# Feed-forward turns reordered: norm over tokens on five columns, double-buffered row mixing, two down tiles interleaved, high parts of h on ScalarE

## The chip, the cores and the metric

The kernel runs on one core of one Trainium2 chip. The metric is the device time of one execution in microseconds (us), lower is better. TensorE, VectorE (DVE), ScalarE (ACT), GpSimd (POOL) and SyncE (SP, which here only starts transfers) run side by side and meet through semaphores.

## The reference

One inference step of an encoder of two layers, all in float32. 512 prompt tokens and 8 x 16 streamed tokens are handled together as T = 640 columns; the model width is 1024, that is eight rows of 128 partitions. Per layer:

```python
h = rmsnorm(x, g_mix[l])
qa, ka, va, cq, ckv, kpe, ga, gb = jnp.split(h @ w_in[l], SPLIT_IDX, axis=-1)
...                                   # two attention branches, A and B
x = x + (sigmoid(ga) * oa + sigmoid(gb) * ob) @ w_out[l]
h = rmsnorm(x, g_ffn[l])
x = x + (silu(h @ w_gate[l]) * (h @ w_up[l])) @ w_down[l]     # d_ff = 2816
```

and at the end one more norm. The norm is `x * rsqrt(mean(x * x) + eps) * g`, the mean over the 1024 channels of one token. The change touches the feed-forward of both layers, the residual additions that feed a norm, and the start of the second layer.

## The kernel before

**Layout and precision.** Activations are transposed: a row `xT[:, c, :]` holds 128 channels of all 640 tokens. TensorE multiplies numbers of reduced precision, so every operand is split into a high part (a rounded copy) and a low part (the rest), and every product of blocks is three pairs of factors: high x high, low x high, high x low. With the 640 tokens in two halves of 320 a block of 128 x 128 weights costs six matmuls of 320 columns. ScalarE usually makes the high part of weights (`high`, L753, from `w_raw` into `w_hi`), GpSimd (`low`, L690, and `lows`, L685) or VectorE (L1909) the low part, `w_lo`. There are two buffers of each, used in turn, one weight unit (up to eight blocks) in each. The signal `w_started` tells that TensorE has begun a unit, and a unit's buffer may be rewritten by `high` when the unit after it has begun. A tile is one output row of 128 channels; `acc` has two slots for it in PSUM, and `s_evac` counts the evacuations.

**Norm of the feed-forward.** After each tile of the output projection VectorE's `residual` adds it to `xT`, makes `h_hi` (x times g) and `h_lo`, and adds ScalarE's square to `sum_x`. In `first_pair` TensorE sums `sum_x` over the partitions by multiplying with ones (`reduce_sum`, L1171, result in `psS`, in every partition), before the seventh block of the first lead tile. ScalarE takes the root of all 640 columns (L884) and VectorE the reciprocal (`invert`, L1801), into `rstd`. The rows of h are multiplied without `rstd`, and the factor is applied to the products.

**Lead pairs.** Of the 22 blocks of d_ff, three are done plainly (`FF_LEAD`): six tiles, gate and up in turn, units UNIT_FF to UNIT_FF + 5. Beside them VectorE, GpSimd and ScalarE prepare the operands of a Strassen scheme for the other 19 pairs: for each k of four, `norm` makes two normed rows (L1977: `norm_a`, `norm_b`), `mix_rows` on GpSimd makes four differences of 320 columns from them (L701 to L706, two tiles `mixed_12` and `mixed_34`), and all are split into high (`norm_high`, `mixed_high`) and low parts (`norm_low`, L1985 and L1987; `mixed_low`, L1993 and L1995). Between them stand the lead tiles' own steps: `lead_gate` (first evacuation, L2002), `lead_silu`, `lead_scale` (L2007, by `rstd`), `lead_up` (second evacuation, L2012), `lead_high` and `lead_low` (the activations `act_hi`, `act_lo`, L2017). The order on each engine is written out in its own `lead_pairs`. There is one buffer of each normed and mixed tile.

**Passes.** The 19 pairs and the leads are worked off in passes of `FF_PASSES` blocks. In a pass the pairs are multiplied (`product`, L1497, seven products of 12 matmuls a pair, from sums of weights that GpSimd makes, L722), evacuated and split into `act_hi`, `act_lo` (L1968); then eight down tiles multiply them with one block for each d_ff block (`pair`, L1460) and add to `xT` (L2221). The last block of the pass's activations is waited for (`s_act`) ahead of the last block of each tile. Seven parts of the next pass's first weights are converted in one batch at the fifth tile (`before_pass`). In the last pass of layer 0 `residual` also prepares the second layer's norm and h. Then layer 1 starts (`lead_pair`): its first two tiles, with the blocks of the second three behind those of the first (`LEAD`); GpSimd makes these units' low parts (L685).

Of the kernel before, what the change touches and what calls it, by code (L numbers as in the profile page):

```python
# [28 lines left out]
F32 = mybir.dt.float32  # L29
# [5 lines left out]
P = 128  # L35
# [27 lines left out]
FF_PASSES = [5, 5, 4, 4, 4]  # L63
# [37 lines left out]
LEAD = 3  # L101
# [52 lines left out]
def gate_acc(g):  # L154

    return 1 if g in (GATES_A - 1, GATES - 1) else 0

# [106 lines left out]
def build(nc, io):  # L264
    with ExitStack() as ctx:
# [97 lines left out]
        norm_a, norm_b = at("norm_a", [P, T], F32, A0 + 3 * T * 4), at("norm_b", [P, T], F32, A0 + 4 * T * 4)  # L363
        mixed_12, mixed_34 = (at(f"mixed{n}", [P, T], F32, A0 + (n_act + 3 + n) * T * 4) for n in range(2))
# [88 lines left out]
        s_spread_again, spread_copied = sem("rstd_spread_again"), sem("rstd_copied")  # L453
        s_norm, s_mixed = sem("normed_rows"), sem("mixed_rows")
# [222 lines left out]
        def _(pool):  # L677
# [14 lines left out]
            def mix_rows(l, k):  # L692

                n = (l * KH + k) * 4
                a1, a2 = norm_a[:, 0:HALF], norm_a[:, HALF:T]
                b1, b2 = norm_b[:, 0:HALF], norm_b[:, HALF:T]
# [4 lines left out]
                pool.tensor_tensor(mixed_12[:, 0:HALF], a2, a1, ALU.subtract).then_inc(s_mixed, 1)  # L701
                pool.tensor_tensor(mixed_34[:, 0:HALF], b2, a2, ALU.subtract).then_inc(s_mixed, 1)
                pool.wait_ge(s_mixed, n + 1)
                pool.tensor_tensor(mixed_12[:, HALF:T], b2, mixed_12[:, 0:HALF], ALU.subtract).then_inc(s_mixed, 1)
                pool.wait_ge(s_mixed, n + 3)
                pool.tensor_tensor(mixed_34[:, HALF:T], b1, mixed_12[:, HALF:T], ALU.subtract).then_inc(s_mixed, 1)  # L706

            def sums(l, i):

                now = l * PAIRS + i  # L710
                src = raw[raw_of(i)]
# [29 lines left out]
        def _(act):  # L741
# [32 lines left out]

            def p1_copy(l, i):
# [24 lines left out]
            def norm_high(l, k):  # L800

                act.wait_ge(s_norm, (l * KH + k) * 2 + 1)
                act.activation(b11_hi[:, k, :], norm_a[:, 0:HALF], ACT.Copy).then_inc(s_nhi, 1)
                act.wait_ge(s_norm, (l * KH + k) * 2 + 2)
                act.activation(b2_hi[:, k, :], norm_b[:, :], ACT.Copy).then_inc(s_nhi, 1)
# [1636 lines left out]
```

## Time and profile before

| | |
|---|---|
| time, median of 3 runs | 1886.0 us (1884.24 to 1887.47) |
| the profiled execution | 1885.44 us |
| its span, first to last instruction | 1883.7 us |
| mean granted clock of TensorE | 0.987 of full speed |
| TensorE / VectorE / ScalarE / GpSimd busy | 95% / 59% / 37% / 28% |
| feed-forward of layer 0, of layer 1 | from 477.15, from 1408.57 us |

Times of the profile are from the span's start. A matmul's recorded length includes its way through the array, so matmuls overlap by 0.16 us in the records, and a recorded gap of TensorE is that much shorter than what it loses. PEclk is the share of full clock that was granted to TensorE in a stretch.

### The profile page before, as it was taken

The page shows a single profiled execution, that of the slowest core. Times are in us where ns is not written, and L with a number is a line of the kernel's source. Part 1 is how long each engine was busy: PE and PEld are TensorE (multiplying, and loading weights), DVE is VectorE, ACT ScalarE, POOL GpSimd, SP SyncE. Part 2 cuts the span into 40 slices and gives each one's busy share as a digit, 9 for nine tenths or more (in the row PEclk, how much of TensorE's full clock was granted, in tenths as well). Part 3 has the DMA queues.
Part 4 walks back from the last instruction along what each step waited for, and adds up shares of the span by engine and source line. Part 5 has one row for each costly group of instructions (what it writes and reads, how often), then busy time and mean ns, then how long its engine had stood idle before and what let it go on. Part 6 is the DMA issues. An engine that isn't in the chain of part 4 may idle for free.

```text
span 1883.7 us, 31342 instructions
## 1 busy us (share of the span) xinstructions
PE 1782.7 (95%) x12078; PEld 1703.1 (90%) x12078; DVE 1106.5 (59%) x1686; ACT 689.1 (37%) x1389; POOL 534.1 (28%) x301
## 2 busy tenths in 40 slices
PE   6999999999899999999889999999997999999997
PEld 6898887999889999999889888779997999999997
DVE  4564455476674746556736543545766757556565
ACT  4244345412332423334321543453123334233344
POOL 1322321233442422323023223112335322323130
PEclk9999999999999999999999999999999999999999
DMA  5223522442113131222221235134421222212212
GB/s 186 86 72 113 143 73 84 136 162 78 47 64 114 48 109 58 100 68 68 68 79 68 78 118 129 55 117 142 141 71 56 80 88 74 95 62 73 91 55 90
DMA packets 63787, 171.24 MB, mean 91 GB/s; under 512 B 8120, under 2 KB 13912, under 8 KB 63512
## 3 DMA queue, kind: packets, MB, share of 16 engines
q1 hardware_dynamic: 62808, 167.73, 27.3%
q10 hardware_dynamic: 864, 1.97, 0.3%
q8 instruction: 73, 1.20, 0.3%
q14 instruction: 42, 0.34, 0.1%
HBM read 151.03 MB, written 19.43 MB: 90 GB/s over the span
## 4 chain that ended last, share of the span: by engine, by line
PE 79%; DVE 7%; ACT 4%; issue 3%; POOL 3%; DMA 2%; SPq 1%; POOLq 0%; DVEq 0%; ACTq 0%
PE acc L1460 31%; PE acc L1319 11%; PE acc L1497 11%; PE psU L1497 9%; PE psS L1497 4%; PE psU L1270 1%; PE psU L1284 1%; PE acc L1249 1%; POOL w_lo L685 1%; DMA w_raw<-in_w 1%; PE acc L1409 1%; PE psU L1299 1%; DVE s_lo L1919 1%; DVE a_lo L1919 1%; ACT pT L927 1%
## 5 line engine op out<-in xcount | busy, mean ns | idle before, releaser
L685 POOL TENSOR_TENSOR w_lo<-w_raw,w_hi 128x1024 fp32r<-128x1024 f32 x102 | 249.6, 2447 | 752.4 <-ACT w_hi L753 752.4
L753 ACT ACTIVATE w_hi<-w_raw 128x1024 fp32r<-128x1024 f32 (+2 forms) x190 | 169.8, 894 | 446.3 <-PE acc L1460 399.0
L722 POOL TENSOR_TENSOR s_raw<-w_raw 128x512 f32<-128x512 f32 x76 | 111.5, 1467 | 475.0 <-DMA w_raw<-in_w_pairs 355.2
L1460 PE MATMUL acc<-act_hi,w_hi 128*128 128x320 f32 x696 | 160.7, 312 | 16.4 <-DVE act_lo L1968 11.8
L1460 PE MATMUL acc<-act_hi,w_lo 128*128 128x320 f32 x696 | 158.6, 309 | 0.0
L1460 PE MATMUL acc<-act_lo,w_hi 128*128 128x320 f32 x696 | 158.6, 309 | 0.0
L2221 DVE TENSOR_TENSOR xT<-acc,xT 128x640 f32<-128x640 f32 x88 | 72.4, 823 | 141.8 <-PE acc L1460 141.7
L1319 PE MATMUL acc<-h_hi,w_hi 128*128 128x320 f32 x512 | 137.2, 349 | 1.2 <-DVE gate L1893 1.2
L1919 DVE TENSOR_TENSOR s_lo<-s_raw,s_hi 128x512 fp32r<-128x512 f32 x152 | 113.0, 758 | 41.6 <-ACT s_hi L773 41.4
L1460 PEld LDWEIGHTS acc<-act_hi,w_hi 128*128 128x128 f32 x696 | 115.6, 188 | 21.5 <-DVE act_lo L1968 14.5
L1460 PE MATMUL acc<-h_hi,w_hi 128*128 128x320 f32 x448 | 109.6, 327 | 25.9 <-POOL w_lo L690 11.0
L773 ACT ACTIVATE s_hi<-s_raw 128x512 fp32r<-128x512 f32 x152 | 94.1, 624 | 77.2 <-PE acc L1497 49.5
L1919 DVE TENSOR_TENSOR a_lo<-w_raw,a_hi 128x512 fp32r<-128x512 f32 x114 | 109.9, 964 | 19.2 <-ACT a_hi L773 19.0
L1319 PE MATMUL acc<-h_hi,w_lo 128*128 128x320 f32 x512 | 116.5, 309 | 0.0
L1319 PE MATMUL acc<-h_lo,w_hi 128*128 128x320 f32 x512 | 116.4, 308 | 0.0
L1460 PEld LDWEIGHTS acc<-act_hi,w_lo 128*128 128x128 f32 x696 | 116.3, 188 | 0.0
L1460 PEld LDWEIGHTS acc<-act_lo,w_hi 128*128 128x128 f32 x696 | 116.3, 188 | 0.0
L1460 PE MATMUL acc<-h_lo,w_hi 128*128 128x320 f32 x448 | 106.1, 319 | 0.0
L1460 PEld LDWEIGHTS acc<-h_hi,w_hi 128*128 128x128 f32 x448 | 78.8, 198 | 30.1 <-POOL w_lo L690 12.1
L1460 PE MATMUL acc<-h_hi,w_lo 128*128 128x320 f32 x448 | 105.8, 319 | 0.0
L927 ACT ACTIVATE pT<-psU 128x256 f32<-128x256 f32 (+6 forms) x128 | 50.3, 406 | 147.3 <-PE psU L1270 84.8
L1319 PEld LDWEIGHTS acc<-h_hi,w_hi 128*128 128x128 f32 x512 | 84.7, 188 | 21.5 <-issue 10.7
(336 smaller groups left out, 4745.3 us busy)
## 6 DMA issues: line engine op xcount, KB each, us to landing
w_raw<-in_w SPq DMA_DIRECT2D x112, 512.0 KB, 3.5
w_raw<-in_w_pairs SPq DMA_DIRECT2D x76, 512.0 KB, 3.8
w_raw<-in_w SPq DMA_DIRECT2D x48, 256.0 KB, 2.6
gates<-gate SPq DMA_DIRECT2D x32, 320.0 KB, 2.2
tmp<-gates SPq DMA_DIRECT2D x32, 320.0 KB, 3.2
w_raw<-in_w SPq DMA_DIRECT2D x32, 320.0 KB, 2.8
cb_t<-in_cb_t SPq DMA_DIRECT2D x16, 256.0 KB, 3.1
cb_v<-in_cb_v SPq DMA_DIRECT2D x16, 256.0 KB, 2.8
```

Source lines behind the costliest of these rows:

```text
L685: pool.tensor_tensor(w_lo[:, s, :], w_raw[:, s, :], w_hi[:, s, :], ALU.subtract).then_inc(s_w_lo, 1)
L722: pool.tensor_tensor(part_raw[o][:, :], x, y, op).then_inc(s_sum, 1)
L753: act.activation(w_hi[:, slot, 0:cols], w_raw[:, slot, 0:cols], ACT.Copy).then_inc(s_w_hi, 1)
L773: act.activation(part_hi[o][:, :], part_source(i, o), ACT.Copy).then_inc(s_part_hi, 1)
L927: last = act.activation(pT[0:rows, j % 2, cols], psT[0:rows, cols], ACT.Copy)
L1249: last = pe.matmul(score_bank(j)[:, 0:(t + 1) * P], qB[0:QK_B, h, t * P:(t + 1) * P], kB[:, h, 0:(t + 1) * P], start=True, stop=True, skip ...
L1270: last = pe.transpose(psT[:, i * P:(i + 1) * P], probs[:, s, i * P:(i + 1) * P], ident[:, :])
L1319: last = pe.matmul(acc[:, gate_acc(g), half, 0:HALF], w, x[:, k, half * HALF:(half + 1) * HALF], start=s0, stop=s1)
L1460: last = pe.matmul(acc[:, m % 2, half, 0:HALF], w, x[:, half * HALF:(half + 1) * HALF], start=s0, stop=s1)
L1497: last = pe.matmul(out, w, x[:, k, cols], start=fresh and s0, stop=s1, skip_group_check=True)
L1919: dve.tensor_tensor(part_lo[o][:, :], part_source(i, o), part_hi[o][:, :], ALU.subtract).then_inc(s_part_lo, 1)
L2221: then(evac, dve.tensor_tensor(two(xT[:, c, :]), acc2(m), two(xT[:, c, :]), ALU.add), alone=g is None and c == KD - 1)
```

## The change

- **Norm on five columns.** TensorE sums each token's squares into one column of five (`token_sums`: 128 tokens in the partitions of each), one block earlier in the first lead tile. Root and reciprocal work on 128 x 5. VectorE spreads the result along a diagonal (`lead_diag`), and TensorE multiplies it with ones, which puts `rstd` of all 640 tokens in `psS`, at the start of the second lead tile. ScalarE copies it to `rstd`; the norm reads `psS`.
- **Mixing double-buffered.** There are two of each normed and mixed tile, and the turns of lead pairs are put in another order on VectorE, ScalarE and GpSimd. ScalarE converts unit UNIT_FF + 2 right after the copy of `rstd`, and GpSimd makes the last lead unit's low part after the last mixing.
- **Down tiles 0 and 1 of each pass interleaved** (`first_down`): all blocks but the last of both, then the last of both. The passes have 5, 4, 4, 4, 5 blocks instead of 5, 5, 4, 4, 4.
- **`before_pass`** converts its seven parts over four tiles.
- **`h_hi`** of the residuals that feed a norm is made by ScalarE (`next_high`) ahead of the square; in the last pass of layer 0 VectorE makes the next unit's low part right after the addition.
- **Layer 1's first two tiles** run one after the other.

```diff
-FF_PASSES = [5, 5, 4, 4, 4]
+FF_PASSES = [5, 4, 4, 4, 5]
...
+LOW_ORDER = [(0, 0), (1, 0), (0, 2), (2, 0), (1, 2), (3, 0), (2, 2), (3, 2)]
...
 # GpSimd
             def mix_rows(l, k):
...
                 pool.wait_ge(s_norm, (l * KH + k) * 2 + 2)
+                if k >= 2:
+                    pool.wait_ge(s_nlo, nlo_count(l, k - 2, 4))
                 if n:
-                    pool.wait_ge(s_nlo, n)
                     pool.wait_ge(s_mixed, n)
...
-                for k in range(KH):
+                for k in range(KH - 1):
                     low(l * UNITS + (UNIT_FF + 2 + k))
                     mix_rows(l, k)
+                mix_rows(l, KH - 1)
+                low(l * UNITS + (UNIT_FF + KH + 1))
...
 # ScalarE
+            def next_high(n, c):
+                act.activation(h_hi[:, c, :], xT[:, c, :], ACT.Copy, scale=g_norm[:, n, c:c + 1]).then_inc(s_hhi, 1)
...
+            def lead_root(l):
+                act.wait_ge(s_warm, l * 4 + 3)
+                act.activation(warm[:, :], eps[:, :], ACT.Sqrt).then_inc(s_warm, 1)
+                act.wait_ge(stat_done, l * 4 + 4)
+                sqt.fire(act.activation(rstd5[:, :], psU[:, 1, 0:T // P], ACT.Sqrt, bias=eps[:, 0:1], scale=1.0 / D_MODEL))
+                act.wait_ge(s_lead_spread, l + 1)
+                act.activation(two(rstd[:, :]), psS[:, :, 0:HALF], ACT.Copy).then_inc(s_lead_copied, 1)
+                high(l, UNIT_FF + 2)
...
+                norm_high(l, 0)
+                lead_silu(l, 0)
+                norm_high(l, 1)
+                high(l, UNIT_FF + 3)
+                mixed_high(l, 0)
+                lead_high(l, 0)
+                norm_high(l, 2)
+                high(l, UNIT_FF + 4)
+                lead_silu(l, 1)
+                mixed_high(l, 1)
+                norm_high(l, 3)
+                high(l, UNIT_FF + 5)
+                lead_high(l, 1)
+                mixed_high(l, 2)
+                mixed_high(l, 3)
...
+            def before_pass(l, p, c):
+                for o in {2: (A11, S2), 3: (A12, S3), 4: (S1, A22), 5: (S4,)}.get(c, ()):
+                    part_high(l, pass_pairs(p)[0], o)
...
+                    next_high(l * 2 + 1, c)
                     sqr.fire(act.activation(sum_x[:, :] if c == 0 else sq[:, c % 2, :], xT[:, c, :], ACT.Square))
...
 # TensorE
-                        if s == 0 and k == KD - 2:
+                        if s == 0 and k == KD - 3:
                             pe.wait_ge(s_xsum, sums)
-                            reduce_sum(sum_x, psS)
+                            token_sums(sum_x, 0, T // P, True, True).then_inc(stat_done, 1)
+                        if s == 1 and k == 0:
+                            pe.wait_ge(s_lead_diag, l + 1)
+                            for half in range(2):
+                                last = pe.matmul(psS[:, half, 0:HALF], ones[:, :], lead_diag[:, half * HALF:(half + 1) * HALF],
+                                                 start=True, stop=True)
+                            last.then_inc(s_lead_spread, 1)
...
-                for k in range(KD + LEAD):
+                lag = LEAD if l == 0 else KD
+                for k in range(KD + lag):
...
+            def first_down(l, unit, tile_, n, seen):
+                u, m = l * UNITS + unit, l * TILES + tile_
+                wait_alone(pe, s_act, seen - 1)
+                for s in range(2):
+                    unit_ready(u + s)
+                    tile_free(m + s)
+                    for k in range(n - 1):
+                        last = down_block(s, k, False)
+                    if s == 0:
+                        last.then_inc(w_started, 1)
+                pe.wait_ge(s_act, seen)
+                down_block(0, n - 1, True).then_inc(acc_full, 1)
+                wait_alone(pe, acc_full, m + 1)
+                down_block(1, n - 1, True, True).then_inc(acc_full, 1)
...
 # VectorE
-                    if l or k:
-                        dve.wait_ge(s_nlo, (l * KH + k) * 4)
-                        dve.wait_ge(s_mixed, (l * KH + k) * 4)
+                    if k >= 2:
+                        dve.wait_ge(s_nlo, nlo_count(l, k - 2, 2))
+                        dve.wait_ge(s_mixed, (l * KH + k - 1) * 4)
                     row = k + n * KH
-                    dve.scalar_tensor_tensor(dst[:, :], xT[:, row, :], g_norm[:, l * 2 + 1, row:row + 1], rstd[:, :],
+                    dve.scalar_tensor_tensor(two(dst[:, :]), two(xT[:, row, :]), g_norm[:, l * 2 + 1, row:row + 1], psS[:, :, 0:HALF],
                                              ALU.mult, ALU.mult).then_inc(s_norm, 1)
...
+            def lead_root(l):
+                dve.wait_ge(s_sqrt, l * 4 + 4)
+                then(chain, dve.reciprocal(rstd5[:, :], rstd5[:, :]))
+                dve.tensor_tensor(free3(lead_diag[:, :]), ident[:, :].unsqueeze(1).to_broadcast([P, T // P, P]),
+                                  rstd5[:, :].unsqueeze(2).to_broadcast([P, T // P, P]), ALU.mult).then_inc(s_lead_diag, 1)
+                dve.wait_ge(s_lead_copied, l + 1)
...
+                norm(l, 0)
+                lead_gate(l, 0)
+                norm_low(l, 0)
+                norm(l, 1)
+                norm_low(l, 1)
+                lead_scale(l, 0)
+                lead_up(l, 0)
+                lead_low(l, 0)
+                mixed_low(l, 0)
+                norm(l, 2)
+                norm_low(l, 2)
+                lead_gate(l, 1)
+                mixed_low(l, 1)
+                norm(l, 3)
+                norm_low(l, 3)
+                lead_scale(l, 1)
+                lead_up(l, 1)
+                lead_low(l, 1)
+                mixed_low(l, 2)
+                mixed_low(l, 3)
                 lead_gate(l, FF_LEAD - 1)
...
-                    then(chain, dve.tensor_scalar(h_hi[:, c, :], xT[:, c, :], g, None, ALU.mult))
+                    if weights is not None:
+                        low(l, *weights)
                     if c > 0:
                         add_square(l, k_sq, c, sum_x, xsum if c == KD - 1 else chain)
+                    dve.wait_ge(s_hhi, seen)
                     then(hr, dve.scalar_tensor_tensor(h_lo[:, c, :], xT[:, c, :], g, h_hi[:, c, :], ALU.mult, ALU.subtract))
```

## Rows read from the trace of the kernel before

**Rows 1.** The page: busy time of the engines; transfers of a pair's weights, to landing.
```profile
PE 1782.7 (95%) x12078; PEld 1703.1 (90%) x12078; DVE 1106.5 (59%) x1686; ACT 689.1 (37%) x1389; POOL 534.1 (28%) x301
...
w_raw<-in_w_pairs SPq DMA_DIRECT2D x76, 512.0 KB, 3.8
```

**Rows 2.** Waits of TensorE in the whole span: total us, times, longest.
```profile
PE acc L1460 <- DVE act_lo L1968: 11.8, 10, 1.5
PE acc L1460 <- POOL w_lo L690: 11.0, 4, 4.0
...
PE acc L1460 <- DVE half_p L2012: 7.7, 4, 3.3
PE acc L1460 <- DVE w_lo L1909: 4.6, 9, 0.7
```

**Rows 3.** Stretches: length, busy time of the five, PEclk, DMA share, GB/s.
```profile
core 0: us, PE busy (x) PEld busy (x) DVE busy (x) ACT busy (x) POOL busy (x), PEclk, DMA share, GB/s
477.15:548.46 71.31, 59.07 (x354) 57.28 (x353) 53.41 (x51) 30.94 (x45) 41.25 (x29) 0.90 0.19 61
569.00:620.00 51.00, 51.00 (x348) 51.00 (x349) 26.59 (x35) 14.86 (x26) 16.50 (x12) 1.00 0.32 105
...
505.34:516.66 11.32, 7.27 (x49) 7.01 (x49) 7.88 (x10) 4.89 (x7) 5.18 (x5) 0.94 0.05 18
516.66:527.28 10.62, 9.79 (x49) 9.56 (x49) 7.06 (x6) 3.75 (x6) 7.99 (x7) 0.74 0.28 95
1408.57:1479.50 70.93, 59.10 (x355) 57.32 (x353) 54.71 (x51) 30.93 (x45) 41.42 (x29) 0.90 0.18 62
1468.47:1479.50 11.03, 9.03 (x62) 8.83 (x61) 10.93 (x13) 7.37 (x14) 5.89 (x4) 1.00 0.45 157
942.87:963.66 20.79, 17.10 (x97) 16.57 (x97) 4.59 (x6) 3.51 (x5) 5.43 (x2) 0.84 0.17 51
826.00:860.00 34.00, 32.11 (x218) 31.58 (x216) 18.04 (x25) 9.06 (x16) 7.11 (x6) 1.00 0.39 129
```

**Rows 4.** Timelines of GpSimd and VectorE in layer 0's lead: start, length, idle before.
```profile
492.27 2.40 POOL L690 TENSOR_TENSOR w_lo<-w_raw,w_hi 128x1024 fp32r<-128x1024 f32 x1 [11.16 <-ACT w_hi L753]
494.63 0.86 POOL L701 TENSOR_TENSOR mixed<-norm_a 128x320 f32<-128x320 f32 x1
...
499.89 3.03 POOL L690 TENSOR_TENSOR w_lo<-w_raw,w_hi 128x1024 fp32r<-128x1024 f32 x1 [1.80 <-ACT w_hi L753]
...
500.56 3.04 DVE L1977 SCALAR_TENSOR_TENSOR norm_b<-xT,g_norm,rstd 128x640 f32<-128x640 f32 x1
```

**Rows 5.** Groups at the kernel's end (1865 to 1884): busy, mean ns, idle before.
```profile
L2263 DVE TENSOR_TENSOR xT<-xT,psS 128x640 f32<-128x640 f32 x6 | 4.5, 813 | 1.4 <-PE psS L1707 1.4
...
L1707 PE MATMUL psS<-diag,ones 128*128 128x320 f32 x4 | 1.3, 458 | 1.4 <-DVE diag L2257 1.4
...
L1692 PE MATMUL psU<-ones,sum_x 128*128 128x1 f32 x10 | 1.2, 242 | 0.0
```

**Rows 6.** Layer 0's last pass: VectorE's timeline, waits (912 to 964); ScalarE's L1135.
```profile
920.95 0.81 DVE L2221 TENSOR_TENSOR xT<-acc,xT 128x640 f32<-128x640 f32 x1
921.80 0.55 DVE L2225 TENSOR_SCALAR h_hi<-xT,g_norm 128x640 fp32r<-128x640 f32 x1
...
925.35 0.82 DVE L2221 TENSOR_TENSOR xT<-acc,xT 128x640 f32<-128x640 f32 x1
...
PE acc L1460 <- DVE w_lo L1909: 3.2, 5, 0.7
...
L1135 ACT ACTIVATE xT<-xT,g_norm x7: 816/817/817, 1845.7 to 1866.9; 128x640 f32<-128x640 f32 x7
```

**Rows 7.** Timelines of VectorE, TensorE and ScalarE at a pass start.
```profile
910.32 0.68 DVE L1909 TENSOR_TENSOR w_lo<-w_raw,w_hi 128x512 fp32r<-128x512 f32 x1
911.28 0.82 DVE L1968 TENSOR_TENSOR act_lo<-four,act_hi 128x640 fp32r<-128x640 f32 x1 [0.27 <-ACT act_hi L798]
...
913.14 0.46 PE L1460 MATMUL acc<-act_hi,w_hi 128*128 128x320 f32 x2
...
913.55 0.63 ACT L753 ACTIVATE w_hi<-w_raw 128x512 fp32r<-128x512 f32 x1 [2.37 <-PE acc L1460]
```

More of the change, by code:

```diff
@@ L1378, in pair, with token_sums @@
                     passes(tile_ + s, s, [(k, hi[:, k, :], lo[:, k, :]) for k in range(n_k)], True, last_wait)
+            def token_sums(src, first, last_, start, stop):
+                for j in range(first, last_):
+                    out = pe.matmul(psU[:, 1, j:j + 1], src[:, j * P:(j + 1) * P], ones[:, 0:1], start=start and j == first,
+                                    stop=stop, skip_group_check=True)
+                return out
             def first_pair(l, unit, tile_, h_seen, sums):
@@ L1465, in passes, with down_block @@
                 last.then_inc(acc_full, 1)
+            def down_block(s, k, final, fires=False):
+                whi, wlo = w_hi[:, s, k * P:(k + 1) * P], w_lo[:, s, k * P:(k + 1) * P]
+                for w, x, s0, s1 in ((whi, act_hi, k == 0, False), (whi, act_lo, False, False), (wlo, act_hi, False, final)):
+                    for half in range(2):
+                        last = pe.matmul(acc[:, s, half, 0:HALF], w, x[:, k, half * HALF:(half + 1) * HALF], start=s0, stop=s1)
+                        if fires:
+                            last.then_inc(w_started, 1)
+                            fires = False
+                return last
+            def first_down(l, unit, tile_, n, seen):
[7 more added lines that the diff above has]
+                    if s == 0:
+                        last.then_inc(w_started, 1)
+                pe.wait_ge(s_act, seen)
+                down_block(0, n - 1, True).then_inc(acc_full, 1)
+                wait_alone(pe, acc_full, m + 1)
+                down_block(1, n - 1, True, True).then_inc(acc_full, 1)
             products = [0]
@@ L1681, in _ @@
                     seen = l * (D_FF // P) + sum(FF_PASSES[:p + 1])
-                    wait_alone(pe, s_act, seen - 1)
+                    first_down(l, unit, tile_, n, seen)
                     whole = p < len(FF_PASSES) - 1 or l < DEPTH - 1
-                    with pe.Fori(0, KD // 2 - (0 if whole else 1)) as i:
-                        pair(l, i, unit, tile_, act_hi, act_lo, n, (s_act, seen))
+                    with pe.Fori(0, KD // 2 - (1 if whole else 2)) as i:
+                        pair(l, i, unit + 2, tile_ + 2, act_hi, act_lo, n)
                     if not whole:
                         last_tiles(l, unit + KD - 2, tile_ + KD - 2, n)
-            def token_sums(src, first, last_, start, stop):
-                for j in range(first, last_):
-                    out = pe.matmul(psU[:, 1, j:j + 1], src[:, j * P:(j + 1) * P], ones[:, 0:1], start=start and j == first,
-                                    stop=stop, skip_group_check=True)
-                return out
             pe.wait_ge(s_final_add, KD - 2)
@@ L2019, in lead_pairs @@
             def lead_pairs(l):
-                for t in range(FF_LEAD - 1):
-                    norm(l, 2 * t)
-                    lead_gate(l, t)
-                    norm_low(l, 2 * t)
-                    mixed_low(l, 2 * t)
-                    norm(l, 2 * t + 1)
-                    lead_scale(l, t)
-                    lead_up(l, t)
-                    lead_low(l, t)
-                    norm_low(l, 2 * t + 1)
-                    mixed_low(l, 2 * t + 1)
+                norm(l, 0)
[18 more added lines that the diff above has]
+                mixed_low(l, 3)
                 lead_gate(l, FF_LEAD - 1)
@@ L2217, in _, with residual @@
                         sig[name].leave(KD // 2)
-                def residual(c, m, k_sq, g):
+                def residual(c, m, k_sq, g, seen=None, weights=None):
                     fill(l, m)
```

103 lines of the change are left out of this document (50 added, 53 removed).

## Prediction, made before the run

> **What bounds the kernel now.** I read the page first: TensorE is busy 95% of the span [rows 1], so only its idle time and its slow time can be won. The list of waits of TensorE says where it idles in the feed-forward: for down projections' last block (`act_lo`), for the low parts of the lead tiles' weights (GpSimd, L690), for `lead_up`'s evacuation (`half_p`) and for low parts made on VectorE (L1909) [rows 2]. The table of stretches then gives prices [rows 3]. A clean stretch runs 348 matmuls in 51.00 us, 0.1466 us each, so a block of six is 0.88 us and a tile of 48 is 7.04. From here on "tile 0" to "tile 5" are the six lead tiles (three gate/up pairs), and in the steps of the lead every instant is given in us after tile 0 starts (477.15 in layer 0, 1408.57 in layer 1).
>
> From tile 0 to the first product of the second pair, layer 0 takes 71.31 us and layer 1 70.93 [rows 3]. Six tiles, the sum over partitions (four matmuls, 0.95 by my estimate: the 1.3 of L1707 less its way through the array [rows 5]) and five products of 12 matmuls need 42.2 + 0.95 + 8.8 = 52 us, so 19 us a layer are lost there. Part is idleness, part is clock: after 4.05 us of waiting (11.32 - 7.27) tile 4 had a granted clock of 0.74, a mix of the levels 2.4 and 1.2 GHz, and took 9.79 us busy where tile 3 took 7.27 [rows 3]. At the layer boundary two tiles take 20.79 instead of 14.1, clock 0.84.
>
> What keeps the lead late is not TensorE but VectorE and GpSimd on the same operands. `norm_b` (two inputs in SBUF) took 3.04 us while GpSimd's `w_lo` ran, and that `w_lo` took 3.03 instead of 2.40 since it had waited for `norm_a` [rows 4]. So the two take turns, whole instructions long. But `xT<-xT,psS`, one input in PSUM, kept 813 ns in all six, with GpSimd multiplying beside it [rows 5].
>
> **The lead, step by step.** Prices: about 0.75 for a VectorE operation of 640 columns and 0.82 for a mixing step (its 0.86 less the overlap), 2.4 for `w_lo` [rows 4], 0.8 for 640 columns on ScalarE and, from 0.63 for 512, an estimate of 1.0 for a `w_hi` of 1024 [rows 6, 7].
> - Norm: the five-column sums are ten loads and matmuls, about 1.2 us [rows 5], in place of the 0.95. They stand a block earlier (after five blocks, 4.4), where `sum_x` is ready at about 4.7, so 0.3 is waited. Root, reciprocal and `diag` need 1.4, the idle time that the same steps cost at the end of the kernel [rows 5], hidden by the three blocks (2.6) that follow. The spread costs 0.95 more of TensorE between tiles 0 and 1, so tile 1 ends at 16.6, 1.2 later than by the old count. The spread's 1.3 from 8.6, then ScalarE's copy: norm rows 0 start at 10.7; the long reciprocal is gone, but the spread waits for tile 0's end.
> - ScalarE's `w_hi` of tile 2 stands behind that copy, done at 11.7, GpSimd's `w_lo` at 14.1: no wait for tile 2 at 16.6.
> - VectorE norms rows 0 and evacuates gate 0 until 13.2, then makes the two low parts in turns with mixing 0, and norms rows 1 from PSUM, free of GpSimd, until 17.8. ScalarE's high parts and `w_hi` of tile 3 end at 19.6, GpSimd's `w_lo` runs from 19.8 (behind a low part) to 22.2, the activation's scaling (SBUF) behind it to 23, `lead_up` to 23.8: tile 3 starts at 23.8 (28.2 before [rows 3]).
> - ScalarE's `act_hi` is there at 24.6. `lead_low` and two mixed low parts, in turns with two steps of mixing 1, take VectorE to 28.4, norm rows 2 to 30. Only then, after the high part (0.8), can ScalarE make `w_hi` of tile 4 (31.8), GpSimd `w_lo` (34.2). Tile 3 ends at 30.9: 3.3 us of waiting stay, against 4.05.
> - Tile 5's `w_lo` now stands behind mixing 2 and 3. From 34.2: eight steps (6.6), 0.2 of their own waits, the six VectorE operations between them (4.2), `w_lo` 2.4: 47.4 against 50.1 before. TensorE has waited some 4 us again, so I charge tile 5 the 2.5 (9.79 - 7.27) of a fallen clock less a little, 2.2: it ends at 56.6.
> - Behind it VectorE sets the pace (pair 0's second half can be loaded only when tile 5's `w_lo` frees its buffer, lands 3.8 later [rows 1], at 51.2, and its four sums end near 57, as before ahead of use): in layer 1, where the first product followed almost at once, 11.03 us passed from tile 5's end to the second pair's first product, though five products are 8.8 [rows 3]. I take 10.4, as the first low part is made earlier: 67.0 against 71.1. **4.1 a layer, 8.2 in all.** Bounds: no gain, if the turns of the two engines fall the other way at two `w_lo` (2 us) and the clock costs more; 9.5 a layer, if the clock never falls and scaling goes ahead of `w_lo`.
>
> **The layer boundary.** Layer 1 now runs unit 0 whole and then unit 1, so unit 1's low part is wanted 7.04 us later instead of 2.6. Two tiles take 14.1 where they took 20.79: 6.7. But the last `w_lo` can queue behind VectorE's last `h_lo`: residual 1.2 late because `sum_x` met GpSimd's earlier `w_lo`, high parts, square and `w_hi` (0.8 + 0.7 + 1.0), then `h_lo` and 2.4, at about 7.7. I charge 0.7: **6.0**, between 4 and 6.7.
>
> **Layer 0's last pass.** A tile took 4.40 us there (920.95 to 925.35), set by VectorE: of which `h_hi` is 0.55 [rows 6], while four blocks are 3.5. Now there are five blocks (4.40), taken from the second pass, where TensorE is the bound and 7.04 us vanish, and `h_hi` is gone from VectorE. ScalarE does some 0.75 + 0.82 + 0.75 a tile. VectorE's chain, from 0.3 after the tile's end, reaches 4.5, and the next residual is due at 4.7. So the tile is TensorE's, and of its waits there (3.2 in five [rows 6], plus 0.16 of drain each) nothing is left: **4.0**, between 2 and 4.5.
>
> Here a rule of the Trainium skill speaks against the change: "ScalarE: Activation LUTs", section "Rules for kernel authors", gives multiplications to VectorE. The rows agree on the price, 817 ns on ScalarE for a scaled copy [rows 6] against 0.55. By that rule `h_hi` would stay, a VectorE tile would be 4.40 + 0.13 for the wider `w_lo`, and 0.13 in six tiles, 0.8 us, would be the whole difference.
>
> **The starts of the passes.** They read as the gain of the change, and I make them a loss. Before, TensorE did a tile's blocks but the last and waited for `act_lo`, 1.53 with four blocks (six passes) and 0.65 with five (four), in all 11.8; in four of the passes 0.35 came later behind a batch of seven parts (4.6 less the 3.2 of the last pass [rows 2, 6]). With drain that is 15.5 us. Interleaving covers `act_lo`, but for four blocks the second unit's `w_lo` is made last but one, at 911.0, where TensorE, which waited 1.53 + 0.16 until `act_lo` was there at 912.1, wants it at 910.4: 0.6 [rows 7]. Then, both weight buffers stay in use until tile 0's last block is over, and only the first matmul of tile 1's last block lets ScalarE convert unit 2. That takes 0.4 to its start (913.14 to 913.55), `w_hi` 0.75 (0.63 at four blocks), `w_lo` 0.82 (0.68) and 0.1 of signals [rows 6, 7], 2.1 (1.8), against 0.88 of cover: 1.2 or 0.9. TensorE's wait for its own tile 0 costs 0.3. Sum 1.53 with five blocks (four passes), 1.84 with four (six), 17.2 in all against 15.5. **+1.7**, from -1 to +6. Spreading the seven parts over four tiles costs nothing: two conversions, `w_hi`, `w_lo` and the residual stay under a tile's 3.5 on each engine; without that cover the 0.35 would return.
>
> **Sum.** -8.2 - 6.0 - 4.0 + 1.7 = -16.5. The profiled execution took 1885.4 us (span 1883.7): 1868.9. The runs' median is 0.6 above it: **1869.5 us**, with its own range of 1863 to 1876. A change under 0.2% (3.8 us) can't be told from none.
>
> **Rivals.**
> - *The clock stays up in the lead* and the turns fall well: tile 5 ends at 54.4 or earlier, another 4 to 5 a layer, 1860. For it: tile 3 also came after a wait (one of the four for `half_p` [rows 2]) and took 7.27 [rows 3]. Against: the forecast's waits are of the size that cost tile 4 its clock. 0.16.
> - *The lead gains nothing*: the two engines are saturated, and reordering only moves which tile waits. Then 1886.0 - 10 + 1.7, 1878. For it: both layers lost the same 19 us [rows 3]. Against: eight norms, 6.5 us, leave the shared turns. 0.15.
> - *Slower: the clock falls at the pass starts.* Three short waits in 4 us replace one. If each of ten starts drew a slow stretch of 2.2 as tile 5 does, that is 22 against 16.5: 1891. It decides from 1.7 a start. Against: a stretch with such a start (826 to 860) kept 1.00 [rows 3]. "TensorE: Matmul & The Clock Gate" of the Trainium skill, section "A second HAM failure mode: psum-queue depth-cycling", describes such short idleness between groups making the clock oscillate; this trace does not show it. 0.05.
> - *No change*: lead nothing, and the boundary's `w_lo` late again in the new order, with starts at +6: 1884. 0.04.
>
> **Numbers.** My forecast 0.60. The range 1858 to 1880 holds it, nearly all of the first two rivals, and leaves out the last two. Faster 0.91, same 0.04, slower 0.05.
>
> **What would show it.** Right: no wait at tile 2, one of 3 us at tile 4 and of 3 to 5 at tile 5, both for `w_lo`; norms of 0.8 to 0.9; a tile of 4.4 in layer 0's last pass without waits; two back-to-back tiles at the boundary with clock 1.00; at each pass start a new wait at tile 2, about 1 us, for `w_lo` L1909. Wrong: norms still blocked by GpSimd, tile 5 not waiting (then the lead gains far more), no wait at tile 2 of the passes (2 us better per layer or more).

## The result, and the profile after

| | before | after |
|---|---|---|
| time, median of 18 runs each | 1886.15 us | 1890.95 us (1887.67 to 1894.84) |
| ratio, 95% interval | | 1.0024 (1.0017 to 1.0031) |
| span of the profiled execution | 1883.7 us | 1887.4 us |
| granted clock of TensorE | 0.987 | 0.989 |

The change made the kernel slower, by 0.24%. The forecast of 1869.5 us and its whole range were wrong: instead of a gain of 16.5 us there is a loss of 4.8, 21 us from the forecast.

The page's busy times and the list of TensorE's waits of the changed kernel answer to [rows 1, 2] (`L1517` is `pair`, `L1529` is `down_block`):

```profile
PE 1785.2 (95%) x12098; PEld 1704.1 (90%) x12098; DVE 1084.3 (57%) x1664; ACT 705.3 (37%) x1415; POOL 534.5 (28%) x301
...
PE acc L1529 <- DVE w_lo L1986: 16.3, 10, 1.8
PE acc L1517 <- POOL w_lo L708: 13.5, 4, 5.1
...
PE acc L1517 <- DVE w_lo L1986: 12.8, 10, 1.7
```

The waits for `act_lo` (11.8 in ten) and for `half_p` (7.7) are gone. In their place stand two waits of ten each for `w_lo` made on VectorE, 29.1 us: one before tile 1's matmuls (`L1529`), one before tile 2's (`L1517`). There are ten passes in the two layers, so each pass start now has both.

The stretches of after, in the columns of [rows 3]: layer 0's lead, its tile 4, the wait and tile 5, the two boundary tiles, layer 1's lead; then layer 0 and layer 1 from the second pair's first product on (to the end of the boundary and of the kernel); last, 3.4 us of a pass start.

```profile
core 0: us, PE busy (x) PEld busy (x) DVE busy (x) ACT busy (x) POOL busy (x), PEclk, DMA share, GB/s
476.95:541.27 64.32, 55.99 (x364) 54.57 (x363) 50.67 (x50) 29.94 (x46) 40.70 (x28) 0.95 0.20 69
...
510.22:517.52 7.30, 7.30 (x48) 7.03 (x48) 6.96 (x8) 2.35 (x4) 7.05 (x6) 1.00 0.21 72
517.52:531.51 13.99, 8.87 (x48) 8.87 (x49) 11.12 (x9) 4.50 (x7) 10.51 (x8) 0.76 0.11 37
942.25:957.12 14.87, 14.34 (x99) 14.07 (x97) 3.73 (x5) 4.07 (x5) 5.48 (x2) 1.00 0.30 103
1400.60:1466.50 65.90, 58.13 (x365) 56.71 (x363) 50.91 (x51) 31.05 (x47) 41.78 (x29) 0.92 0.20 67
...
541.27:957.28 416.01, 400.50 (x2690) 395.97 (x2691) 247.87 (x333) 147.89 (x258) 111.27 (x73) 1.00 0.23 76
...
1466.50:1887.40 420.90, 395.42 (x2620) 389.47 (x2620) 242.37 (x333) 145.77 (x257) 104.45 (x71) 0.98 0.23 75
...
564.03:567.45 3.42, 3.42 (x15) 3.42 (x14) 0.00 (x0) 0.00 (x0) 0.01 (x1) 0.50 0.69 244
```

Against [rows 3] the leads are shorter by 7.0 and 5.0 us and the two boundary tiles by 5.9 (20.79 to 14.87), about as forecast or better. Layer 1 from the second pair on took 404.2 us before and takes 420.9: there, where little but the pass starts changed, 16.7 us are lost. The pass start shows how. Three timelines of the first pass's start (TensorE, ScalarE, VectorE; start, length, idle before):

```profile
560.69 0.46 PE L1529 MATMUL acc<-act_hi,w_lo 128*128 128x320 f32 x2
562.90 0.56 PE L1529 MATMUL acc<-act_hi,w_hi 128*128 128x320 f32 x2 [1.74 <-DVE w_lo L1986]
563.29 0.46 PE L1529 MATMUL acc<-act_lo,w_hi 128*128 128x320 f32 x2
...
564.81 0.73 PE L1529 MATMUL acc<-act_hi,w_lo 128*128 128x320 f32 x2
565.35 0.74 PE L1529 MATMUL acc<-act_hi,w_hi 128*128 128x320 f32 x2
...
572.10 0.42 PE L1517 MATMUL acc<-act_hi,w_hi 128*128 128x320 f32 x1 [1.73 <-DVE w_lo L1986]
...
558.63 0.47 ACT L821 ACTIVATE four<-four 128x320 f32<-128x320 f32 x1 [4.57 <-DVE four L2030]
561.25 0.74 ACT L777 ACTIVATE w_hi<-w_raw 128x640 fp32r<-128x640 f32 x1 [2.15 <-PE acc L1529]
...
569.73 0.74 ACT L777 ACTIVATE w_hi<-w_raw 128x640 fp32r<-128x640 f32 x1 [7.12 <-PE acc L1529]
...
562.02 0.82 DVE L1986 TENSOR_TENSOR w_lo<-w_raw,w_hi 128x640 fp32r<-128x640 f32 x1 [1.96 <-ACT w_hi L777]
...
570.57 1.47 DVE L1986 TENSOR_TENSOR w_lo<-w_raw,w_hi 128x640 fp32r<-128x640 f32 x1 [0.61 <-ACT w_hi L777]
```

TensorE ends tile 0's four blocks at 561.15 and stands still for tile 1's weights. ScalarE had nothing to do from 559.10 on: its `w_hi` for tile 1 waited 2.15 us, for TensorE. In `first_down` the signal `w_started` for tile 0's unit is put on the last matmul of its n - 1 blocks (`if s == 0: last.then_inc(w_started, 1)` behind the loop), and `high` waits for it before it rewrites the other buffer. So the conversion, `w_hi` and then `w_lo`, begins just when TensorE wants its product. Unit 2 takes tile 0's weight buffer, which is free only when tile 0's last block is over; so its conversion (569.73 to 572.04) is covered by tile 1's last block alone, 0.88 us: the second wait. And at 564 matmuls come 0.265 us apart instead of 0.147: the granted clock is 0.50, 1.2 GHz, for 3.4 us.

### The profile page after: what moved, and what is told of

Same layout as the page of the kernel before. It is cut to its first block, busy times and chain, and to the rows that moved or that the text cites. A ratio compares the mean times of both kernels' runs of the same rounds, so it can differ in the third digit from the quotient of the medians.

```text
span 1887.4 us, 31384 instructions
## 1 busy us (share of the span) xinstructions
PE 1785.2 (95%) x12098; PEld 1704.1 (90%) x12098; DVE 1084.3 (57%) x1664; ACT 705.3 (37%) x1415; POOL 534.5 (28%) x301
## 4 chain that ended last, share of the span: by engine, by line
PE 84%; ACT 4%; POOL 4%; DVE 3%; issue 3%; DMA 2%; SPq 1%; POOLq 0%; ACTq 0%; DVEq 0%
PE acc L1517 32%; PE acc L1362 12%; PE acc L1581 11%; PE psU L1581 9%; PE acc L1529 4%; PE psS L1581 4%; PE psU L1313 1%; PE psU L1327 1%; POOL w_lo L708 1%; ACT w_hi L777 1%; DVE w_lo L1986 1%; PE acc L1292 1%; PE psU L1342 1%; DMA w_raw<-in_w 1%; ACT pT L969 1%
## 5 line engine op out<-in xcount | busy, mean ns | idle before, releaser
L1517 PE MATMUL acc<-act_hi,w_hi 128*128 128x320 f32 x518 | 119.0, 311 | 12.8 <-DVE w_lo L1986 12.8
L1517 PE MATMUL acc<-h_hi,w_hi 128*128 128x320 f32 x448 | 107.4, 322 | 19.9 <-POOL w_lo L708 13.5
L1517 PE MATMUL acc<-act_lo,w_hi 128*128 128x320 f32 x518 | 118.0, 309 | 0.0
L1517 PE MATMUL acc<-act_hi,w_lo 128*128 128x320 f32 x518 | 118.0, 309 | 0.0
L1517 PE MATMUL acc<-h_hi,w_lo 128*128 128x320 f32 x448 | 104.8, 316 | 0.0
L1517 PE MATMUL acc<-h_lo,w_hi 128*128 128x320 f32 x448 | 104.7, 316 | 0.0
L1517 PEld LDWEIGHTS acc<-act_hi,w_hi 128*128 128x128 f32 x518 | 86.1, 188 | 15.4 <-DVE w_lo L1986 15.4
L1517 PEld LDWEIGHTS acc<-h_hi,w_hi 128*128 128x128 f32 x448 | 77.7, 195 | 23.0 <-POOL w_lo L708 14.5
L1517 PEld LDWEIGHTS acc<-act_hi,w_lo 128*128 128x128 f32 x518 | 86.5, 188 | 0.0
L1517 PEld LDWEIGHTS acc<-act_lo,w_hi 128*128 128x128 f32 x518 | 86.5, 188 | 0.0
```

What stands on the lines that cost most here:

```text
L1517: last = pe.matmul(acc[:, m % 2, half, 0:HALF], w, x[:, half * HALF:(half + 1) * HALF], start=s0, stop=s1)
```

## The experiments

**Theory A**: the loss is the two conversions at each pass start, the first exposed by the late signal and the second by too short a cover; everything else in the change gains about what was forecast. **Rivals**: the clock alone, falling at these starts whatever their waits; or other parts, ScalarE's longer list of work above all. Where an expectation numbers its own theories, its letters are its own.

The ratios carry intervals of 0.16 to 0.28% to either side, 3 to 5 us. Single edits are therefore read from stretches, which repeat better: layer 1 after its lead, where all kernels below but the interleaved ones do nearly the same, measured 404.01 to 404.20 us in eight of them and 405.09 in one, where a wait of 1 us fell just behind the first product instead of ahead of it. The leads repeat less well: in the seven kernels whose lead is that of the change they took 63.88 to 65.46 us in layer 0 and 65.15 to 66.20 in layer 1. The table gives the lengths by the traces: layer 0's lead, the rest of it to the end of the boundary, the attention stages of layer 1 (where the change touches only who makes `h_hi`), its lead, its rest.

| kernel | lead 0 | rest 0 | attention 1 | lead 1 | rest 1 |
|---|---|---|---|---|---|
| before | 71.31 | 415.00 | 445.11 | 70.93 | 404.20 |
| after | 64.32 | 416.01 | 443.32 | 65.90 | 420.90 |
| early_signal | 64.18 | 407.65 | 445.26 | 66.01 | 408.79 |
| one_after_other | 64.17 | 403.00 | 446.23 | 66.09 | 404.12 |
| interleave_alone | 70.94 | 429.90 | 442.57 | 70.90 | 417.01 |
| short_interleave | 65.46 | 400.43 | 441.67 | 65.15 | 399.40 |
| norm_from_sbuf | 66.82 | 402.96 | 445.12 | 67.71 | 404.19 |
| lag_three | 65.27 | 408.88 | 445.82 | 66.20 | 404.12 |
| passes_before | 63.88 | 405.71 | 445.60 | 66.20 | 404.11 |
| low_before_mix | 63.83 | 402.95 | 444.91 | 63.84 | 404.08 |
| one_after_other_again | 64.15 | 402.92 | 445.02 | 65.30 | 404.11 |
| h_hi_vector | 64.28 | 402.16 | 444.61 | 63.82 | 405.09 |
| h_hi_vector_passes | 65.35 | 405.16 | 445.10 | 64.16 | 404.01 |
| short_low_first | 63.80 | 399.05 | 443.06 | 63.80 | 397.70 |

**early_signal**: the changed kernel with the signal on tile 0's first matmul.

```diff
-                        last = down_block(s, k, False)
-                    if s == 0:
-                        last.then_inc(w_started, 1)
+                        down_block(s, k, False, s == 0 and k == 0)
```

> The changed kernel, but the first matmul of tile 0 tells that its unit has begun, as before the change; the interleaving stays. Theory A (the loss sits in the interleaved starts: the second unit's conversion is let go only when all blocks of tile 0 but the last are done, and unit 2's when one block is left): the first wait of each start falls from 1.5 to 1.8 to 0.6 with four blocks and about 0 with five, the wait at tile 2 stays at 1.0 to 1.7; 13 us of waits and some of the slow clock go, 1871 to 1878 us. Theory B (the clock: several waits in a few us make it fall, whatever their length): the waits shrink but the clock still falls, 1880 to 1886. Theory C (the loss is not in the interleaving but in ScalarE's longer turns, with the high parts of h on it and the parts of the next pass spread): the waits for low parts stay, 1888 to 1892.

1871.29 us, 0.9914 (0.9896 to 0.9932) of before, about 20 us less than the changed kernel. Its waits of TensorE, two stretches (the rest of layer 0; the same pass start as above) and two lines of ScalarE there:

```profile
PE acc L1517 <- DVE w_lo L1984: 13.0, 10, 1.8
...
PE acc L1529 <- DVE w_lo L1984: 2.6, 6, 0.4
...
542.09:949.74 407.65, 398.53 (x2690) 394.46 (x2691) 248.75 (x333) 147.95 (x258) 111.32 (x73) 1.00 0.23 78
...
558.30:571.12 12.82, 10.92 (x73) 10.42 (x73) 6.65 (x8) 3.32 (x5) 5.03 (x4) 1.00 0.35 128
...
559.44 0.47 ACT L821 ACTIVATE four<-four 128x320 f32<-128x320 f32 x1 [4.57 <-DVE four L2028]
559.82 0.73 ACT L777 ACTIVATE w_hi<-w_raw 128x640 fp32r<-128x640 f32 x1
```

ScalarE's conversion follows the step before it at once. Unit 1's wait falls from 16.3 to 2.6 (six passes with four blocks, 0.44 each), unit 2's stays at 13.0, and no pass start has a fallen clock: in the pass start above it is 1.00. So the clock does not fall at these starts whatever their waits, against the first rival: with the long first waits gone it stayed up.

**one_after_other**: the changed kernel with tiles 0 and 1 run by the old `pair`.

```diff
-                    first_down(l, unit, tile_, n, seen)
+                    wait_alone(pe, s_act, seen - 1)
...
-                    with pe.Fori(0, KD // 2 - (1 if whole else 2)) as i:
-                        pair(l, i, unit + 2, tile_ + 2, act_hi, act_lo, n)
+                    with pe.Fori(0, KD // 2 - (0 if whole else 1)) as i:
+                        pair(l, i, unit, tile_, act_hi, act_lo, n, (s_act, seen))
```

> The changed kernel with the down tiles one after the other again, each waiting for the last activation before its last block, as before the change; all else stays. Theory A: the starts lose the 15.5 us that they lost before, instead of the 43 that I read in the changed kernel (30.6 recorded, 0.16 for each of 30 waits, some 7.5 of slow clock): 1860 to 1868 us. Theory B: no slow clock at the starts, the same number. Theory C: the starts lose little less, waits for low parts on VectorE stay above 15 us in sum, 1880 to 1892.

1863.15 us, 0.9871 (0.9854 to 0.9889). Its pass starts are those of before, with the waits for `act_lo` [rows 2]:

```profile
PE acc L1517 <- DVE act_lo L2045: 11.8, 10, 1.5
```

Everything in the change but the interleaving is worth 1.3%, and even with the early signal the interleaving costs 4.7 us in each layer's rest.

**interleave_alone**: the kernel before with `first_down` alone.

> The kernel before with the interleaved first two down tiles and nothing else of the change (passes of 5, 5, 4, 4, 4). Theory A: 20 us of waits more, 1902 to 1912 us with the slow clock that they draw. Theory C: it gains or loses under 4 us, 1882 to 1890. What I wrote before the run (1.7 us lost) would be 1888.

1913.09 us, 1.0148 (1.0123 to 1.0172), 1 us above the expected range. The rests are longer than before by 14.9 and 12.8, together 27.7, with nothing of ScalarE's new work in the kernel: against the second rival. The waits of TensorE in layer 0's rest have the same two groups (11.5 here includes the last pass and the batch of seven parts, as before the change):

```profile
PE acc L1460 <- DVE w_lo L1936: 11.5, 11, 2.1
PE acc L1472 <- DVE w_lo L1936: 8.0, 5, 1.7
```

The clock fell at three of its ten starts. Two had a first wait of 1.75 us, but two others with 1.75 kept 1.00; at the third the first wait was 1.50, and the fall came behind the second, of 1.88 (TensorE's timeline and the stretch):

```profile
931.20 0.56 PE L1460 MATMUL acc<-act_hi,w_hi 128*128 128x320 f32 x2 [1.88 <-DVE w_lo L1936]
...
931.50:936.00 4.50, 4.50 (x22) 4.50 (x21) 3.33 (x5) 1.26 (x2) 0.00 (x0) 0.62 0.18 58
```

**short_interleave**: the early signal, and only two blocks of tile 1 ahead of tile 0's last block, the rest of tile 1 behind it, so that two or three blocks cover unit 2 instead of one; unit 1 is converted ahead of the last evacuations, and TensorE's wait for the end of tile 0 is gone.

```diff
 # TensorE, first_down
+                for k in range(n - 1):
+                    down_block(0, k, False, k == 0)
...
+                for k in range(2):
+                    down_block(1, k, False)
+                pe.wait_ge(s_act, seen)
+                down_block(0, n - 1, True).then_inc(acc_full, 1)
+                for k in range(2, n):
+                    last = down_block(1, k, k == n - 1, k == 2)
+                last.then_inc(acc_full, 1)
...
 # ScalarE; VectorE's low part moves ahead of times in the same way
-                silu_second(l, pairs[-1])
                 high(l, UNIT_DOWN + KD * p + 1, cols=n * P)
+                silu_second(l, pairs[-1])
```

> The changed kernel with a shorter interleaving: tile 0's blocks but the last, the signal at its first matmul; two blocks of tile 1; tile 0's last block; then the other two or three blocks of tile 1, whose first matmul lets unit 2 be converted. ScalarE and VectorE convert the second unit ahead of the last pair's silu and product. Theory A: act_lo is covered by two blocks (1.76), unit 2's conversion (1.8 to 2.1) by two or three (1.76 or 2.64): each start loses 0 to 0.4, 1848 to 1858 us. Theory B: short waits may still draw a slow clock. Theory C: no better than the kernel with one tile after the other.

1850.53 us, 0.9806 (0.9787 to 0.9825): faster than both kernels. The waits of TensorE in layer 0's rest and that stretch:

```profile
PE acc L1517 <- DVE w_lo L1988: 2.3, 4, 0.9
...
542.05:942.48 400.43, 397.62 (x2690) 396.01 (x2691) 249.46 (x333) 147.42 (x256) 110.12 (x72) 1.00 0.23 79
```

Here the interleaving does what it could do: `act_lo` covered, unit 1 in time, and of unit 2's waits 0.27 to 0.96 left in six starts. It is worth 2.6 us in layer 0 and 4.7 in layer 1 over tiles one after the other. In layer 0 this stretch began with a fallen clock behind the lead's last wait (0.72 over its first 6 us), which cost about 1.4; without it short_low_first below is 4.0 ahead there.

The next four change one thing each in one_after_other, the base from here on.

**norm_from_sbuf**: `psS[:, :, 0:HALF]` in `norm` becomes `two(rstd[:, :])`, the same numbers in SBUF.

> The kernel with its down tiles one after the other (1863.15 us, ratio 0.9871 to before), and in it only the norm's third operand changed: rstd in SBUF instead of the same values in psS. Theory A (the lead gains because the norms leave the turns with GpSimd): of eight norms a layer four or more meet GpSimd again and take 1.6 to 3 us instead of 0.8, and the lead loses 3 to 6 us a layer: 1868 to 1874. Theory B (the lead gains by the new order and the second buffers alone): within 3 us of 1863.

1867.12 us, 0.9900 (0.9873 to 0.9927), just under theory A's range and outside B's. Only the leads grew, by 2.65 and 1.6 (2.4 against the repeat). VectorE's timeline here, and in the changed kernel at the same step:

```profile
494.31 1.50 DVE L2055 SCALAR_TENSOR_TENSOR norm_a<-xT,g_norm,rstd 128x640 f32<-128x640 f32 x1
495.73 1.50 DVE L2055 SCALAR_TENSOR_TENSOR norm_b<-xT,g_norm,rstd 128x640 f32<-128x640 f32 x1
```

```profile
492.60 0.87 DVE L2055 SCALAR_TENSOR_TENSOR norm_a<-xT,g_norm,psS 128x640 f32<-128x640 f32 x1
493.39 0.87 DVE L2055 SCALAR_TENSOR_TENSOR norm_b<-xT,g_norm,psS 128x640 f32<-128x640 f32 x1
```

With two inputs in SBUF a norm takes turns with GpSimd's mixing, 1.48 to 1.50 us in six of eight of a layer; with one in PSUM all eight take 0.87 or 0.88. The Trainium skill ("SBUF — State Buffer", "Who interferes with whom") says the same of a VectorE instruction with two SBUF inputs beside a GpSimd instruction that reads SBUF; this trace agrees, 1.50 against 0.87.

**lag_three**: `lag = LEAD` in both layers.

> The same base (1863.15, ratio 0.9871), and in it only layer 1's first two tiles interleaved with a lag of three blocks, as before. Theory A (running them one after the other gave 6.0 to 6.7 us): 1869 to 1870.5. Theory B (the boundary was shortened by the low parts being made earlier, whatever the order of blocks): 1863 to 1865.

1868.85 us, 0.9910 (0.9885 to 0.9935): theory A, 0.15 us under its range. Layer 0's rest grew by 5.9 (its lead's 1.1 lies within the spread above), of which one wait is 4.0 (waits of TensorE at the boundary):

```profile
PE acc L1465 <- POOL w_lo L703: 4.0, 1, 4.0
```

**passes_before**: `FF_PASSES` as before, 5, 5, 4, 4, 4.

> The same base (1863.15, ratio 0.9871), and in it only the passes of 5, 5, 4, 4, 4 blocks instead of 5, 4, 4, 4, 5. Theory A (a tile of layer 0's last pass needs its fifth block to cover VectorE's or ScalarE's chain of some 4.4 us): layer 0's last pass loses most of 4.0 us, 1866 to 1868, less or more by what layer 1's last pass does with four blocks. Theory B (taking h_hi off VectorE was enough): within 1.5 us of 1863.

1864.45 us, 0.9883 (0.9855 to 0.9910). The time lies at the upper end of theory B's range, the stretch is clearer: layer 0's rest grew by 2.7, less than theory A's 4.0 and more than B's 1.5. Only one wait of 0.35 of it lies between the last pass's tiles; most lies at the two boundary tiles, which wait for GpSimd's low parts, 0.99 and 1.09 against the one wait of 0.55 in the base:

```profile
PE acc L1465 <- POOL w_lo L703: 2.1, 2, 1.1
```

**low_before_mix**: GpSimd makes the last lead unit's low part ahead of the last four mixing steps.

> The same base (1863.15, ratio 0.9871), and in it only GpSimd's order: the last lead unit's low part ahead of the last four mixing steps, as before the change. Theory A (lead tile 5's wait for that low part is the largest left, and what comes behind has room): 2 to 4 us a layer less, 1856 to 1860. Theory B (behind tile 5 VectorE's low parts of the last mixed rows set the pace, so the wait only moves): 1861 to 1866.

1859.20 us, 0.9865 (0.9838 to 0.9891). The time lies in A's range, its cause does not: the leads went from 64.17 and 66.09 (65.30 in the repeat) to 63.83 and 63.84 only, in layer 0 hardly out of the spread, although the clock stayed at 1.00 through both leads (0.95 and 0.92 in the base). Waits of TensorE in layer 0's lead, its stretch, and the part of it behind tile 5:

```profile
PE acc L1515 <- POOL w_lo L708: 2.4, 1, 2.4
PE acc L1515 <- DVE half_p L2096: 2.2, 1, 2.2
PE acc L1579 <- DVE s_lo L1994: 1.4, 1, 1.4
PE acc L1579 <- DVE a_lo L1994: 1.4, 1, 1.4
...
478.19:542.02 63.83, 54.66 (x364) 52.85 (x363) 53.21 (x51) 31.29 (x47) 42.72 (x29) 1.00 0.20 69
...
528.03:542.02 13.99, 9.53 (x62) 8.83 (x61) 13.85 (x14) 7.89 (x14) 9.78 (x7) 1.00 0.36 122
```

Tile 5's wait fell from 3.8 to 2.2 and is now for VectorE's evacuation; what it gave came back as waits of the products for low parts. Behind tile 5 VectorE sets the pace (busy 13.85 of 13.99 us), as theory B has it, and a higher clock only buys more idleness.

The base ran once more, beside the last three kernels.

> The base of the single edits once more (the change with its down tiles one after the other; 0.9871 to before when it first ran), so that the two kernels below stand beside it on one chip. Every theory: 0.986 to 0.988 of before.

1861.29 us, 0.9873 (0.9856 to 0.9890), as expected.

**h_hi_vector**: in the base, ScalarE's two `next_high` and VectorE's wait for them taken out, and `then(chain, dve.tensor_scalar(h_hi[:, c, :], xT[:, c, :], g, None, ALU.mult))` put back behind the addition.

> The base with h's high parts in both residuals back on VectorE, ScalarE making none, the passes kept at 5, 4, 4, 4, 5. Theory A (the fifth block covers VectorE's tile whoever makes h_hi; the move itself is worth 0.13 us a tile): 0 to 1.5 us more than the base. Theory B (the move to ScalarE is what freed the last pass and the out projection): 3 us more or above.

1858.90 us, 0.9865 (0.9848 to 0.9881). Neither theory: it is no slower. Layer 0's rest is 0.8 shorter, and 0.7 of it is the boundary, where TensorE no longer waits 0.55 for GpSimd's `w_lo` behind a late chain.

**h_hi_vector_passes**: the same with the passes of before.

> The same with the passes back at 5, 5, 4, 4, 4 as well, so that layer 0's last pass stands as before the change but for the order of its low parts. Theory A (either part alone frees the pass, the two together are worth the forecast 4.0): 3 to 5 us more than the base. Theory B (the passes of 5, 4, 4, 4, 5 were worth some 2 us and the move of h_hi nothing more): 2 to 2.5 us more.

1862.96 us, 0.9881 (0.9864 to 0.9897), 1.7 us above the base. Layer 0's rest is 405.16, 2.2 above the base, which is theory B's number. But not all of it is the passes': the first 6 us of this stretch had a clock of 0.72, where the base (the second row) kept 1.00:

```profile
543.87:549.87 6.00, 6.00 (x30) 6.00 (x31) 4.24 (x6) 1.56 (x3) 1.00 (x1) 0.72 0.01 3
542.45:548.45 6.00, 5.99 (x39) 5.73 (x40) 5.66 (x8) 2.71 (x5) 2.71 (x2) 1.00 0.01 3
```

It did nine matmuls fewer in them, a loss of about 1.4 us that has nothing to do with the passes. So the fifth block is worth 2.7 with `h_hi` on ScalarE, and about 1.6 of the 3.0 between the two kernels with `h_hi` on VectorE. Neither theory is shown.

**short_low_first**: short_interleave and low_before_mix together.

> The best order of the pass starts so far (interleaved with two blocks of cover, 0.9806 to before) with GpSimd's low part of the last lead unit ahead of the last mixing. If the low clock is what tile 5's wait costs beside its idleness, the clock holds through the lead and 3 to 4 us go: 1844 to 1848, 0.978 to 0.979 of before. If the products behind wait for all that tile 5 gains: within 1.5 us of 1850.5.

1846.75 us, 0.9801 (0.9784 to 0.9819), within the first range and the fastest kernel here. By the traces the leads are 1.7 and 1.4 shorter than short_interleave's; by the times the two can't be told apart. The clock of the leads was 0.97, not 1.00.

## Why the prediction was wrong

**The failed step** is "The starts of the passes": forecast +1.7, measured about +30 (the two rests of after against one_after_other, 836.9 to 807.1, whose starts still are those of before). Of the 15.5 us that it charged to the old starts 2.0 were waits for the batch of seven parts, which `before_pass` takes away; without them its own number is +3.7. The sign that it named, a new wait of about 1 us at tile 2 of each pass, came true; the larger wait, at tile 1, it did not foresee. Terms, for ten starts:

- Unit 1's `w_lo`: forecast 0.6 in six passes, measured 1.5 to 1.8 in all ten, 16.3. The step took the instant 911.0 [rows 7] from the trace of before, where the first matmul of tile 0 set ScalarE free. The change moved that signal to the last matmul of tile 0's n - 1 blocks, in two lines of the diff that the step did not follow. early_signal puts the signal back and takes 13.7 of the 16.3.
- Unit 2's `w_lo`: the mechanism was right ("both weight buffers stay in use"), the size low: 12.8 recorded, 15.4 lost, against 10.2 (four of 1.2, six of 0.9). In two of the four starts with five blocks the `w_lo` took 1.47 and 1.44 where 0.82 was charged.
- The clock: forecast 0. In four of ten starts 3.4 us ran at 0.50, with matmuls 0.265 apart instead of 0.147: 1.5 each, 6.1. This is a part of the rival with the fallen clock, at 1.5 in four starts in place of 2.2 in ten, and by itself it would not have decided; that the rival's 1891 is the measured time is luck. The Trainium skill ("TensorE: Matmul & The Clock Gate", "A second HAM failure mode: psum-queue depth-cycling") tells of the clock swinging with short idleness between groups; here it fell behind four of the five first waits of 1.74 to 1.78, and behind none of the shorter ones. Interleave_alone shows that the length of the first wait alone does not decide it; what does stays open.
- What a wait costs beyond its recorded idle time: 0.16 of drain and 0.10 of a slow first pair of matmuls (562.90 to 563.29 where 0.29 is usual), for thirty waits 7.8. The thirty are the first, the second and, between them, TensorE's wait for the end of its own tile 0, 0.15 recorded. The forecast's terms are times lost, with the drain in them and without the 0.10; so, like for like, unit 1 lost 18.9 against 3.6 and the wait for tile 0 4.1 against 3.0.

Together 16.3 + 12.8 + 1.5 (the waits for tile 0) + 7.8 + 6.1 = 44.5; the old starts, 11.8 + 10 x 0.26 = 14.4. The difference, 30.1, is the 29.8 measured.

**The lead**: right in its mechanism, low in size, 7.0 and 5.0 against 4.1 a layer. After tile 0's start in layer 0, tile 2 began at 16.7 without a wait, tile 3 at 23.7 (forecast 23.8), tile 4 at 33.3 (34.2) after 2.36 of waiting (3.3) and at full clock, tile 5 at 45.7 (47.4; the step's own terms, 34.2 + 6.6 + 0.2 + 4.2 + 2.4, give 47.6) after 5.12 of waiting, its end was 54.6 (56.6). About 4 to 5 us of the two leads are the operand in PSUM; what the five columns, the second buffers and the order have each of the rest was not separated.

**The boundary**: right. 5.9 against 6.0, by after's stretch and by lag_three; the 0.7 charged for the late `w_lo` was 0.53 of waiting and 0.16 of drain, and it comes from `h_hi` on ScalarE.

**Layer 0's last pass**: more was gained than the forecast 4.0 (rest 0 without interleaving fell by 12.0, 6.1 beside the boundary), and only in part for the reason given. The step gave the gain to the fifth block and to `h_hi` leaving VectorE. But in h_hi_vector_passes, where the tiles of this pass differ from before only in the place of VectorE's `w_lo`, the five waits for it (3.2 [rows 6], 4.5 with 0.26 each) are gone as well. VectorE's timelines, of before and of that kernel:

```profile
922.97 0.82 DVE L1806 TENSOR_TENSOR sum_x<-sum_x,sq 128x640 f32<-128x640 f32 x1 [0.61 <-ACT sq L1144]
...
919.85 0.82 DVE L2314 TENSOR_TENSOR xT<-acc,xT 128x640 f32<-128x640 f32 x1
...
923.67 0.82 DVE L2314 TENSOR_TENSOR xT<-acc,xT 128x640 f32<-128x640 f32 x1
```

Of the 4.40 us of a tile VectorE spent 0.61 idle, waiting for ScalarE's square, with the `w_lo` still to come. With the low part ahead of that wait nothing is idle, and a tile takes 3.82 even with `h_hi` on VectorE (919.85 to 923.67). The fifth block is worth 2.7, most of it at the boundary. Moving `h_hi` is worth nothing (-0.8): the Trainium skill's rule weighed there, multiplications to VectorE, would have done better here. With both undone 9.8 of the 12.0 remain, about 11.2 without the fallen clock of that stretch: the boundary, the place of the low part, and the seven parts over four tiles, which were not tried alone.

Of the sum, -12.0 in the leads, -12.0 in layer 0's rest, +29.8 at the starts and -2.0 in the stages ahead of the leads, where it touches little, give the +3.7 between the two spans. The attention of layer 1 alone varies from 441.7 to 446.2 over these executions.

## What to carry to other kernels

When a loop is reordered, follow every signal in it to whoever waits for it: a buffer's release that moves from the first instruction of a group to its last turns a hidden conversion into a wait, even if all the work stays as it was. An instant read from the old trace holds only as long as its trigger stays where it was. And interleaving two tiles ties up both of their buffers: leave enough of the second tile behind the first one's end to cover the conversion of the third.

## What the runs showed of the hardware

- TensorE's clock dropped to 0.50 for 3.4 us, about 1 us after the end of a wait, behind some waits of 1.7 to 1.9 us and not behind others: in the changed kernel behind four of the five first waits of 1.74 to 1.78 us and none of the five of 1.50; in interleave_alone behind two of the four of 1.75 and behind a second wait of 1.88, but not behind one of 2.13; with the early signal, where the first wait was 0.44 or nothing and a second one of up to 1.8 us stayed, at no start.
- At that clock matmuls of 320 columns came 0.265 us apart against 0.147: 1.8 times, not twice.
- A three-operand VectorE instruction of 640 columns took 0.87 us with one input in PSUM and 1.50 with both in SBUF, beside the same GpSimd work; with both in SBUF and GpSimd idle (the first of each lead) it took 0.89.
- With VectorE's `w_lo` ahead of the step that waits for ScalarE, a tile of layer 0's last pass took 3.82 us instead of 4.40, the work unchanged.
